# A hybrid SSD and attention layer on eight cores: the late weight loads in other row lengths, with gaps, and begun by two engines

### What does this kernel compute?

```python
def token_mixer(x, ...):
    z, xbc, dt, q, k, v, ga, gb = jnp.split(x @ w_in, IN_SPLITS, axis=-1)
    ...                       # convolution, SSD, gated norm -> y_ssd; window attention -> y_att
    merged = jax.nn.sigmoid(ga) * (y_ssd @ w_pa) + jax.nn.sigmoid(gb) * (y_att @ w_pb)
    return merged @ w_o

def swiglu(x, w_gu, w_down):
    gate, up = jnp.split(x @ w_gu, 2, axis=-1)
    return (jax.nn.silu(gate) * up) @ w_down

h = token_mixer(x, ...)
x = layer_norm(DEEPNORM_ALPHA * x + h, ln1_g, ln1_b)
x = layer_norm(DEEPNORM_ALPHA * x + swiglu(x, w_gu, w_down), ln2_g, ln2_b)
```

### What was edited?

It changes the form in which the late weights are loaded; the arithmetic stays.

- w_pb (16 loads) and the first half of w_pa (16 loads): two pieces of 4 KB for each partition, in two blocks of HBM.
- The second half of w_pa (16 loads): rows of 8 KB, 12 KB apart in HBM. w_o (16 loads): rows of 8 KB, 256 bytes apart.
- The first round of w_gu: 15 loads of 2 MB (rows of 16 KB, into two neighbouring slots) between two loads of 1 MB. SyncE begins one when both slots are free, and both chunks count as landed when the whole load has.
- The second round of w_gu (32 loads): four pieces of 2 KB for each partition.
- w_down: every second chunk's load is begun by ScalarE, in its own instruction stream, the others by SyncE.
- Sixteen loads of 64 bytes in 1 to 16 partitions into a buffer that nothing reads, begun by SyncE behind the last load of the second round of w_gu; SyncE waits for them ahead of the final store.

```diff
+        pair_first = {c for c in range(chunk_of["wide", W_GU, 0] + 1, chunk_of["wide", W_GU + 1, KT - 1], 2)}
+        loads, landed, landings = [], {}, [0] * RING
+        for kind, c, t, details in chunk_steps:
+            if c - 1 in pair_first:
+                landed[c] = landed[c - 1]
+                continue
+            landings[c % RING] += 16
+            landed[c] = (c % RING, landings[c % RING])
+            loads.append((kind, c, 1 + (c in pair_first), details))
+
+        def on_act(c):
+            return c > chunk_of["wide", W_DOWN, 0] and c % 2 == 1
...
+            if w == W_PB:
+                return a["w_pb"][k].rearrange("j p c -> p j c")
+            if w == W_PA:
+                if k < KT:
+                    return a["w_pa"][k].rearrange("j p c -> p j c")
+                return a["w_pa_wide"][k - KT, :, 0:CHUNK]
+            if w == W_O:
+                return a["w_o"][k, :, 0:CHUNK]
...
+            if r == 0:
+                n = KT * up + k
+                if c in pair_first:
+                    return a["w_gu_pairs"][(n - 1) // 2]
+                return a["w_gu_ends"][min(n, 1)]
+            return a["w_gu"][up, k].rearrange("j p c -> p j c") if r == 1 else a["w_gu_last"][up, k]
...
-            for kind, c, t, details in chunk_steps:
-                src = source(kind, details)
-                if c >= RING:
-                    sp_eng.wait_ge(chunk_used, c - RING + 1)
-                slot = c % RING
-                sp_eng.dma_start(ring[:, slot, 0:src.shape[1]], src).then_inc(chunk_landed[slot], 16)
+            for kind, c, n, details in loads:
+                if on_act(c):
+                    continue
+                if c + n > RING:
+                    sp_eng.wait_ge(chunk_used, c + n - RING)
+                src = source(kind, c, details)
+                sp_eng.dma_start(target(c, n, src), src).then_inc(chunk_landed[c % RING], 16)
...
+                if (kind,) + details == ("wide", W_GU + 3, KT - 1):
+                    for k in range(1, 17):
+                        sp_eng.dma_start(probe[0:k, 16 * (k - 1):16 * k], a["feat"][0:k, 16 * (k - 1):16 * k]
+                                         ).then_inc(probe_landed[k - 1], 16)
+            for k in range(16):
+                sp_eng.wait_ge(probe_landed[k], 16)
...
             def chunk_here(c):
-                pe.wait_ge(chunk_landed[c % RING], 16 * (c // RING + 1))
+                slot, value = landed[c]
+                pe.wait_ge(chunk_landed[slot], value)
                 return ring[:, c % RING, :]
...
             for kind, c, t, details in steps:
+                ahead = c + RING - 1 if c is not None else 0
+                if ahead in load_of and on_act(ahead):
+                    act.wait_ge(chunk_used, ahead + 1 - RING)
+                    src = source(load_of[ahead][0], ahead, load_of[ahead][1])
+                    act.dma_start(target(ahead, 1, src), src).then_inc(chunk_landed[ahead % RING], 16)
...
-        "w_pb": w_pb,
-        "w_pa": np.concatenate([quad_rows(v["w_pa"][n * D_MODEL:(n + 1) * D_MODEL], 4) for n in range(2)]),
-        "w_o": quad_rows(v["w_o"], QUADS),
-        "w_gu": np.stack([gu_round(512 * r, 512) for r in range(2)]),
+        "w_pb": pieces(w_pb, 2),
+        "w_pa": pieces(quad_rows(v["w_pa"][0:D_MODEL], 4), 2),
+        "w_pa_wide": pitched(quad_rows(v["w_pa"][D_MODEL:], 4), 1024),
+        "w_o": pitched(quad_rows(v["w_o"], QUADS), 64),
+        "w_gu_pairs": first[1:-1].reshape(KT - 1, 2, P, CHUNK).transpose(0, 2, 1, 3).reshape(KT - 1, P, 2 * CHUNK),
+        "w_gu_ends": np.stack([first[0], first[-1]]),
+        "w_gu": np.stack([pieces(w, 4) for w in gu_round(512, 512)]),
```

More of the change, by code:

```diff
@@ L293, in hybrid_trunk @@
         sqrt_warm = sbuf("sqrt_warm", 1)
+        probe = sbuf("probe", 256, at=mixer_only)
         wide_ps = ctx.enter_context(nc.psum_tensor("wide_ps", [P, 2, 512], F32))
@@ L330, in hybrid_trunk @@
         dve_step = sem("dve_step")
+        probe_landed = [sem(f"probe_landed{n}") for n in range(16)]
+        pair_first = {c for c in range(chunk_of["wide", W_GU, 0] + 1, chunk_of["wide", W_GU + 1, KT - 1], 2)}
[9 more added lines that the diff above has]
+            return c > chunk_of["wide", W_DOWN, 0] and c % 2 == 1
         def wait_chunk(eng, c):
@@ L371, in hidden_round, with source, target @@
             return sum(HIDDEN_ROUNDS[:r]), HIDDEN_ROUNDS[r]
+        def source(kind, c, details):
+            if kind == "dt":
+                return a["w_dt"]
+            if kind == "kv":
+                return a["w_kv"][details[0]]
+            if kind == "tall":
+                return a["w_tall"][details[0], details[1]]
+            w, k = details
+            if w < W_PB:
+                return a["w_wide"][w, k]
+            if w == W_PB:
[6 more added lines that the diff above has]
+                return a["w_o"][k, :, 0:CHUNK]
+            if w == W_DOWN:
+                return a["w_down"][k] if k < KT_H - 1 else a["w_down_last"][k - KT_H + 1]
+            r, up = divmod(w - W_GU, 2)
+            if r == 0:
[4 more added lines that the diff above has]
+            return a["w_gu"][up, k].rearrange("j p c -> p j c") if r == 1 else a["w_gu_last"][up, k]
+        def target(c, n, src):
+            size = int(np.prod(src.shape[1:])) // n
+            slots = ring[:, c % RING:c % RING + n, 0:size]
+            if n == 2:
+                return slots.rearrange("p n c -> p (n c)")
+            if len(src.shape) == 3:
+                return slots.rearrange("p n (j c) -> p (n j) c", j=src.shape[1])
+            return slots[:, 0]
         block = ctx.enter_context(nc.Block())
@@ L380, in _ @@
             sp_eng.dma_start(feat[:], a["feat"]).then_inc(consts_landed, 16)
[L382 to L401, removed]
-            sp_eng.dma_start(x_own[:], a["x_own"]).then_inc(consts_landed, 16)
-            for kind, c, t, details in chunk_steps:
-                src = source(kind, details)
-                if c >= RING:
-                    sp_eng.wait_ge(chunk_used, c - RING + 1)
-                slot = c % RING
-                sp_eng.dma_start(ring[:, slot, 0:src.shape[1]], src).then_inc(chunk_landed[slot], 16)
+            sp_eng.dma_start(x_own[:], a["x_own"]).then_inc(consts_landed, 16)
+            for kind, c, n, details in loads:
[5 more added lines that the diff above has]
+                sp_eng.dma_start(target(c, n, src), src).then_inc(chunk_landed[c % RING], 16)
                 if c in (1, 2):
@@ L674, in _ @@
             act.wait_ge(consts_landed, 64)
+            load_of = {n: (k, d) for k, n, t, d in chunk_steps}
             for kind, c, t, details in steps:
+                ahead = c + RING - 1 if c is not None else 0
[3 more added lines that the diff above has]
+                    act.dma_start(target(ahead, 1, src), src).then_inc(chunk_landed[ahead % RING], 16)
                 if kind == "small":
@@ L687, in _ @@
                     slot, index = chunk_of[chunk] % RING, split_index[chunk]
-                    act.wait_ge(chunk_landed[slot], 16 * (chunk_of[chunk] // RING + 1))
+                    act.wait_ge(chunk_landed[slot], landed[chunk_of[chunk]][1])
                     if index == 0:
@@ L1106, with pieces, pitched @@
     vectors = [np.repeat(v[n][None], QUADS, axis=0) for n in ("dt_bias", "a_log", "d_skip")]
+    def pieces(w, n):
+        return w.reshape(w.shape[0], P, n, -1).transpose(0, 2, 1, 3)
+    def pitched(w, more):
+        return np.concatenate([w, np.zeros(w.shape[:2] + (more,), np.float32)], axis=2)
+    first = gu_round(0, 512).reshape(2 * KT, P, CHUNK)
     w_down = quad_rows(v["w_down"], H_BLOCKS)
```

### Where does the old version spend its time?

One profiled execution on the slowest core, in us unless ns is written; L12 is line 12 of the kernel. 1 busy time (PEld: TensorE's weight loads), 2 busy tenths in 40 slices (PEclk: granted clock), 3 DMA queues, 4 the chain that ended last, 5 costly groups with the idle time before them and its releaser, 6 DMA issues.

```text
span 1064.8 us, 10471 instructions; the slowest of 8 cores (1059.0 to 1064.8 us)
## 1 busy us (share of the span) xinstructions
PE 782.0 (73%) x4429; PEld 365.3 (34%) x4429; DVE 280.3 (26%) x476; ACT 202.5 (19%) x297; POOL 1.2 (0%) x6
## 2 busy tenths in 40 slices
PE   2777897988989999698956766656565656656665
PEld 0445575765757677576600101000000100100000
DVE  0342744547456655464500001000000000000001
ACT  2232523334343533242300100000000000000000
POOL 0000000000000000000000000000000000000000
PEclk9999898989999999899965565555655555565556
DMA  8999999999999999999999999999999999999994
GB/s 286 340 338 335 343 337 334 343 343 303 340 314 338 343 337 327 342 343 333 341 340 341 335 342 343 335 338 342 337 343 338 341 329 344 338 333 344 339 335 169
DMA packets 50462, 353.14 MB, mean 332 GB/s; under 512 B 5608, under 2 KB 5996, under 8 KB 10860
## 3 DMA queue, kind: packets, MB, share of 16 engines
q1 hardware_dynamic: 50416, 352.48, 97.8%
HBM read 352.19 MB, written 0.26 MB: 331 GB/s over the span
## 4 chain that ended last, share of the span: by engine, by line
DMA 61%; PE 28%; DVE 6%; ACT 3%; issue 2%; SPq 1%; DVEq 0%; ACTq 0%
DMA ring_sb<-w_gu 16%; DMA ring_sb<-w_tall 11%; DMA ring_sb<-w_down 11%; PE wide_ps L491 9%; PE tall_ps L510 9%; DMA ring_sb<-w_pa 7%; DMA ring_sb<-w_gu_last 6%; PE tall_ps L512 4%; DMA ring_sb<-w_o 3%; DMA ring_sb<-w_dt 3%; DMA ring_sb<-w_down_last 2%; DMA ring_sb<-w_kv 2%; PE y_ps L617 2%; DVE conv_sb L866 2%; ACT w_hi_sb L694 2%
## 5 line engine op out<-in xcount | busy, mean ns | idle before, releaser
L491 PE MATMUL wide_ps<-ring_sb,x_t_sb 128*32 128x512 f32 (+1 forms) x768 | 165.5, 959 | 101.8 <-DMA ring_sb<-w_gu 72.9
L510 PE MATMUL tall_ps<-x_hl_sb,w_hi_sb 128*128 128x512 f32 x640 | 233.9, 405 | 8.5 <-DVE proj_sb L853 4.8
L512 PE MATMUL tall_ps<-x_hl_sb,w_lo_sb 128*128 128x256 f32 x640 | 181.4, 283 | 0.0
L969 DVE TENSOR_TENSOR w_lo_sb<-ring_sb,w_hi_sb 128x1024 fp32r<-128x1024 f32 (+1 forms) x98 | 116.9, 1214 | 216.5 <-ACT w_hi_sb L694 216.3
L510 PEld LDWEIGHTS tall_ps<-x_hl_sb,w_hi_sb 128*128 128x128 f32 x640 | 121.6, 190 | 70.4 <-issue 37.3
L694 ACT ACTIVATE w_hi_sb<-ring_sb 128x1024 fp32r<-128x1024 f32 (+1 forms) x98 | 100.7, 1045 | 158.8 <-PE tall_ps L512 78.2
L512 PEld LDWEIGHTS tall_ps<-x_hl_sb,w_lo_sb 128*128 128x128 f32 x640 | 121.6, 190 | 0.0
L491 PE MATMUL wide_ps<-ring_sb,hidden_t_sb 128*32 128x512 f32 (+1 forms) x360 | 80.3, 984 | 48.5 <-DMA ring_sb<-w_down 47.7
L491 PEld LDWEIGHTS wide_ps<-ring_sb,x_t_sb 128*32 128x32 f32 x768 | 20.1, 140 | 243.5 <-DMA ring_sb<-w_gu 164.6
L491 PE MATMUL wide_ps<-ring_sb,x_own_sb 128*32 128x512 f32 x640 | 89.6, 665 | 15.2 <-DMA ring_sb<-w_wide 15.2
L1041 DVE TENSOR_TENSOR hidden_sb<-gate_h_sb,wide_ps 128x512 f32<-128x512 f32 (+1 forms) x3 | 1.9, 643 | 270.9 <-PE wide_ps L491 270.9
(11 more groups left out here) (161 smaller groups left out, 411.3 us busy)
## 6 DMA issues: line engine op xcount, KB each, us to landing
ring_sb<-w_wide SPq DMA_DIRECT2D x80, 1024.0 KB, 17.0
ring_sb<-w_gu SPq DMA_DIRECT2D x64, 1024.0 KB, 29.1
ring_sb<-w_tall SPq DMA_DIRECT2D x48, 1024.0 KB, 16.6
ring_sb<-w_down SPq DMA_DIRECT2D x43, 1024.0 KB, 28.8
ring_sb<-w_pa SPq DMA_DIRECT2D x32, 1024.0 KB, 22.6
ring_sb<-w_gu_last SPq DMA_DIRECT2D x32, 768.0 KB, 22.8
ring_sb<-w_pb SPq DMA_DIRECT2D x16, 1024.0 KB, 18.1
ring_sb<-w_o SPq DMA_DIRECT2D x16, 1024.0 KB, 29.2
```

Source lines behind the costliest of these rows:

```text
L491: mm = pe.matmul(wide(w)[OWN * j:OWN * j + OWN, first:first + n], stationary(w, k), weights[:, n * j:n * j + n], start=k == 0 and residual ...
L510: pe.matmul(bank, hi[:, cols], x.rearrange("p o t -> p (o t)"), start=m == 0 and k == 0, stop=False, skip_group_check=True)
L512: mm = pe.matmul(bank[:, 0:SEQ], lo[:, cols], x[:, 0, :], start=False, stop=m == 1 and k == KT // 2 - 1, skip_group_check=True)
L969: V.tensor_tensor(w_lo[:, m, 0:n], ring[:, slot, cols], w_hi[:, m, 0:n].bitcast(F32), ALU.subtract).then_inc(lo_done, 1)
```

### How fast was the old version?

| | us |
|---|---|
| time, median of 3 runs | 1078.09 (1076.67 to 1078.82) |
| span of the profiled execution, slowest core | 1064.8 (cores 1059.0 to 1064.8) |
| TensorE matmul busy, share of the span | 782.0 (73%) |
| VectorE busy | 280.3 (26%) |
| ScalarE busy | 202.5 (19%) |
| DMA in the chain that ended last | 61% of the span |
| matmuls in that chain | 28% of the span |

### What did the forecast say?

The prediction took the weight stream to bound the kernel from the w_pa stage on. It added 0.5 us for 2 KB rows and 0.7 us at the end to 1078.1 us, giving about 1079.3 us, range 1075 to 1088.

### What happened to the run time?

The kernel now needs 0.74% more time.

| | us |
|---|---|
| before, median of 19 runs | 1076.76 (1064.82 to 1081.12) |
| after, median of 19 runs | 1084.68 (1072.59 to 1087.04) |
| ratio | 1.0074, 95% interval 1.0051 to 1.0097 |
| profiled execution after | time 1081.75, spans of the cores 1067.5 to 1080.0 |

The kernel became slower by 0.74%, about 8.0 us (5.5 to 10.4 us). TensorE, VectorE and ScalarE are as busy as before (783.0, 280.9 and 202.9 us). The page shows 64958 packets where it showed 50462, and the bytes are the same.

What follows compares the result with a forecast made beforehand.

Steps and rivals of the forecast that it cites:

- no difference as the likeliest case: Whole kernel: the time most likely stays the same as before, chance 0.48, though the sum gives about 1079.3 us.
- the weight stream sets the pace in the late stages: From the w_pa stage on: DMA share 1.00, TensorE busy 28.9 us of 45, so time is bytes over rate.
- other row lengths cost nothing, and the 2 KB rows 0.5 us: Late weight loads: 4 or 16 KB rows cost nothing; about 98 us of 2 KB rows cost +0.5 us.
- The rival that was named: Late weight loads: fixed cost per row worth 0.22 KB, 2 KB rows lose 8% of 98 us; slower: 0.37.
- Its way to 1088 us: Fixed row cost: 8% of 98 us lost, 4 KB rows 2.6 us more, 16 KB rows giving back 1.3 us.
- the tiny loads cost nothing: Sixteen tiny loads: hold SyncE 6.2 us, less than the 29.32 us in flight; queue never empty, cost 0.
- the double loads of 16 KB rows stall nothing: First w_gu round: TensorE gets two chunks, 4 us of work, while eight slots load over 20 us: no stall.
- two engines beginning the w_down loads add 0.7 us at the end: End of w_down: neighbouring chunks may land together, leaving a second half chunk to multiply after the last transfer, +0.7 us.
- Rows with gaps: Late weight loads: gaps cost nothing; in the faster case, longer and gapped rows load 2% faster through about 200 us, 1075 us.

### Why the range of the prediction held and its sum came out too low

The prediction was 1079.3 us, 1.2 us more than before, with a range of 1075 to 1088 us and no difference as the likeliest case. Measured were 1084.7 us, 8.0 us more than the 1076.8 us of the kernel before in the same comparison: inside the range, because a rival was priced into it, and not by the terms of the sum.

The main cause of the slowdown is the loading of w_gu's second round in rows of 2 KB instead of 8 KB. The transfer engines then moved 316 GB/s where they moved 340, because each row costs them a fixed time beside its bytes; the loads set the pace there, so the loss reached the end. The round took 106.1 us instead of 100.2. A smaller part, an estimated 2 to 3 us, goes to the rows of 4 KB further ahead. Putting back the 8 KB rows in that round alone brought the time to 1077.08 us, ratio to the kernel before 1.0005 (0.9969 to 1.0041); the 2 KB rows alone made the kernel before slower, ratio 1.0111 (1.0034 to 1.0188).

The size of the fixed time follows from three row lengths. A load of 1 MB spread evenly over 16 engines gives each 8 rows of 8 KB, 32 of 2 KB or 64 of 1 KB. At 340, 316 and 286 GB/s a load takes 3.08, 3.32 and 3.67 us. That is 0.23 us for 24 more rows and 0.35 us for 32 more: 10 ns and 11 ns a row (8 and 11 ns if the 8 KB rows are taken at 336 GB/s, their rate on the chip that ran the 1 KB rows). Thirty-two loads at 0.23 us more are 7.5 us; the round itself grew by 5.9 us, and the kernel lost 8.0 us (5.5 to 10.4).

The traces' records of single transfers show the fixed time directly. They hold one record for each row, 16512 of 2048 bytes in the trace after, for the 16384 rows of the 32 loads and 128 others. The most frequent duration is 46 ns for 1 KB, 84 for 2 KB, 159 for 4 KB, 234 for 6 KB and 309 ns for 8 KB: 75 ns for each 2 KB and about 9 ns for each row, a straight line through five lengths. The means are longer, but four rows of 2 KB still took 416 ns together where one of 8 KB took 389 (the trace with the 2 KB rows alone), 9 ns for each row more.

Point by point:

- That the weight stream sets the pace in the late stages was right. The 5.9 us that the second round lost, 100.2 to 106.1 us, stayed in the sum up to the end of w_down, 309.8 to 316.7 us.
- That other row lengths cost nothing, and the 2 KB rows 0.5 us, was the step that failed. It was read from a stretch of 6 KB rows at 336 GB/s beside stretches of 8 KB rows at 337 and 339: too small a step in the row length to show a cost for each row, and the scatter hid it. The term measured 5.9 us in the round, 7.5 us by the rates, twelve to fifteen times what was put down.
- The rival that was named, a fixed cost for each row worth 0.22 KB of transfer, with 8% lost on the 2 KB rows, is the mechanism that was found: 10 ns at 21 GB/s an engine are 0.21 KB, and the 2 KB rows lost 7%. That its size came out so well is luck, since it rests on a step from 339 to 336 GB/s that is hardly larger than the scatter. Its way to 1088 us was a loss of 9.9 us, within the measured 5.5 to 10.4. It also charged 2.6 us for the 4 KB rows, and the traces bear this out: the stretch with most of them moved 331 GB/s where the same stretch moved 339 before, and two rows of 4 KB took 400 ns in the mean where one of 8 KB took 389 (the changed kernel with 8 KB rows put back in the second round), an estimate of 2.8 us for the 32 loads. In ten runs of that kernel the median of the eight cores ended 1.9 us later than before (1072.6 and 1070.8 us), less than the interval of the whole time can show.
- That the tiny loads cost nothing was not tested alone. They held SyncE for 6.0 to 10.3 us on the eight cores, where 6.2 us were put down, and are among the parts that together made the median of the cores 1.9 us later.
- That the double loads of 16 KB rows stall nothing held: the first round took 94.2 us after 95.7 before. Whether the 1.5 us are the saved rows (30 chunks with 4 rows fewer an engine would make 1.2 us, an estimate from the 10 ns) no run decides.
- That two engines beginning the w_down loads add 0.7 us at the end was too small a picture. The second queue does not wait behind the first: w_down's loads got ahead of w_gu's third round, which took 84 us for 74, and w_down took 126.5 for 135.4. Alone, it left the time from the first round to the end at 309.0 us (309.8 before).

The trace after had a tempting other story. SyncE's issue of a load rose from 0.33 to 3.10 us, and the chain of waits ran through its queue. Two runs show that this is the consequence. Rows of 1 KB raised the issue only to 3.54 us, and the rate fell to 286 GB/s and not to half; with every second load begun by ScalarE the rate stayed at 314 GB/s, and SyncE's issues became longer, 6.5 us. An issue that is held up by busy transfer engines looks like a slow issuer.

The Trainium skill, in DMA: Bandwidth & Descriptors, section Specifications, gives 512 B as the least transfer for the full rate. This case does not agree: rows of 1 and 2 KB moved 286 and 316 GB/s where 8 KB moved 340. The Trainium skill, in DMA: Bandwidth & Descriptors, section Issuing engines are not separate DMA queues, says that loads begun by several engines run on the same 16 DMA engines and that only issue time is saved; the 314 GB/s with two issuers agree.

Rows with gaps showed no cost: the stretch of w_pa that holds them moved 338 GB/s (337 before).

Open: whether the fixed time arises in the engines' reading or writing, and what the 4 KB rows and the tiny loads cost the whole kernel by themselves. None was tried alone.

### What carries over to other kernels?

Where the loads set the pace, count rows, not only bytes: here each row cost a transfer engine about 10 ns. That is little at 8 KB, where a row takes 384 ns; against it, rows of 2 KB lost 7% of the rate and rows of 1 KB 16%; a stretch of mostly 4 KB rows lost 2%. A DMA share of 1.00 says that the engines are occupied, so read the GB/s beside it; and before a long issue is blamed, look at the time to landing: here 17 us from issue to landing, five loads' worth, meant that the issuer waited for the engines, not they for it.

### What did the runs show of the hardware?

- A row's most frequent time on a transfer engine was 46, 84, 159, 234 and 309 ns for 1, 2, 4, 6 and 8 KB: about 9 ns and 75 ns for each 2 KB.
- The issue of a 1 MB load in 512 rows took 0.38 us at the least and up to 13.8 us where loads before it were still in flight, 0.33 us in 128 rows with nine loads' worth in flight.
- Where the rows lie made no difference that shows: 2 KB rows 256 bytes apart moved 316 to 321 GB/s, those 256 KB apart 314 to 319.
- Two issuing engines' queues are served side by side: w_down loads begun by ScalarE landed 14.4 us after their issue in the median while SyncE's took 29.1 us (the trace after, slowest core), and the stage that they overtook grew by 10 us.
